# A decoder layer with 32 experts on one core: searches, expert rows, the last weights and the last outputs put into another order and other sizes

## The chip, the core and the metric

The kernel runs on one core of one Trainium2 chip. The metric is the device time of that core in microseconds (us). The kernel before took 1026.0 us, the median of three runs that lay between 1025.08 and 1026.76.

## The reference

The program computes one step of one decoder layer: 512 new prompt tokens and 8 sample tokens, 1024 columns wide, in float32. After a mixer (a short convolution, a stick-breaking attention and a memory cross-attention, joined by gates) each token goes to two of 32 experts: the best of four groups, and in it the best two of eight experts. What matters here is this last part:

```
x1 = x + sum(sigmoid(gate_logits) * branch) @ w_o
h  = rms_norm(x1, norm2)
g_idx  = argmax(h @ w_group + b_group)
top_v, top_i = top_k(e_logits of that group, 2)
gate   = softmax(top_v) * g_prob[g_idx]
for each token t and each of its experts e:
    y[t] += gate * ((silu(h[t] @ w1[e]) * (h[t] @ w3[e])) @ w2[e])
out = x1 + y
```

w1 and w3 are 1024 x 512 and w2 is 512 x 1024 for each expert, so one expert has 6.29 MB of weights and all have 201 MB. The inputs are drawn with a fixed seed, so which token goes to which expert does not change from run to run.

## The kernel before

**Stages.** Up to about 540 us the mixer runs, and the router behind it. Then the experts run one after the other, n = 0 to 31, each with a block of up to 64 rows (CAP = 64). Two experts make a pair (PAIRS = 16); an expert with more than 64 rows gets extra blocks at the end (the "over" tiles), under a branch that is taken only if there are any.

**Weights.** SyncE's queue (SP) loads them into a ring of three buffers, w_a, w_b and w_c, each with w1, w3 and w2. w1 and w3 come in halves of 1 MB along the contraction (k = 0 to 3 and 4 to 7), w2 comes whole, in 2 MB. A half is loaded when the half in the buffer has been used, which TensorE counts in the semaphore up_ps, and w2 when the down product has left it (y2_ps). SyncE goes through these waits in order.

**Rows of an expert.** The router gives a rank within its expert to each token. VectorE turns ranks into one-hot matrices, and TensorE "finds" things by products with them (find, L1391 with at_pos as the one-hot stationary operand): the token numbers of all experts' slots (find_ids), and later their gates and the scales rs2 (the reciprocal root mean squares of norm2), 64 columns. Expert 0 is treated apart: its rows come from a product of x1 with the one-hot matrix hot (hot_rows, hot_slots), so it needs no gather. For the pairs after it GpSimd gathers their rows from DRAM (gather, L770), and TensorE turns them to columns in two halves of 512 columns (turn_rows, turn_pair), each of which VectorE copies into xg_t (rows_out, semaphore xgt_sb).

**An expert on TensorE.** up_and_gate multiplies the 64 rows with w1 and w3 for k = 0 to 7, into the upper and the lower 64 partitions of one bank. VectorE scales the result by rs2 into up_sb (up_out, L2783), TensorE turns it (turn_up, L824), ScalarE makes the sigmoid and VectorE the product in three parts (act_out, L2790 and L2792), and TensorE multiplies by w2 (down, L1528). The result is split into a high and a low part in a reduced form of float32: ScalarE writes the high part times the gate (top, L2009), VectorE the rest (y_rest_out, L2797), both in two halves of 64 rows, laid so that one 128-row operand holds the high part of one column half above the rest of it. GpSimd builds one-hot matrices `spread` of 64 slots against 512 tokens (spread_block, L779), the same in both halves of the partitions. give_back (L1504) multiplies them for the four tiles of 128 prompt tokens, a pair of experts at a time, and VectorE adds the result to x1 (add_back, L2803). The 8 sample tokens go another way: ScalarE copies the first 8 rows of each result (stash), TensorE multiplies them with a small one-hot matrix few_hot once in eight experts (give_few, L1542), and VectorE adds them (add_few, L2812).

**Places that the change touches.** In expert 0's up product the search for gates and scales stands between the two halves (L1487 to L1489), and in expert 1's the search for the over tiles (L1490 to L1493). VectorE copies the former's result into slots before its first up_out:

```
                if n == 0:
                    dve.wait_ge(ids_ps, 2)
                    dve.tensor_copy(slots[:, 1:3, 0:NE], ...).then_inc(ids_ok, 1)
                    dve.wait_ge(ids_ok, 3)
                up_out(slot_rs[:, n:n + 1])
```

On VectorE a chain of small steps (L2713 to L2728) counts the extra blocks ahead of that. On GpSimd the first two spread blocks wait for ids_ok 2, the copy of the slots' token numbers. At the end TensorE gives back tile 1, tile 2, tile 0 (with x1 added by an identity product, L1588, and read out by ScalarE) and tile 3, and then the sample products of the last eight experts; SyncE stores tiles 1, 2 and 3 and half of the samples' rows, ScalarE tile 0 and the other half. Each engine runs its own program in the order in which it is written, and semaphores alone link them.

## Time and profile before

| what | value |
|---|---|
| median of three runs | 1026.0 us (1025.08 to 1026.76) |
| profiled execution, own time | 1026.13 us |
| its span in the trace | 1024.4 us |
| TensorE (PE) busy | 982.1 us, 96% of the span |
| TensorE weight loads (PEld) | 672.9 us, 66% |
| VectorE (DVE) | 583.1 us, 57% |
| ScalarE (ACT) | 351.0 us, 34% |
| GpSimd (POOL) | 164.5 us, 16% |
| bytes moved by DMA | 282.70 MB, mean 276 GB/s |
| chain that ended last | PE 61%, SPq 14%, DMA 8%, DVE 8% |

The profile is one execution, and times in it count from the span's start. The table's busy shares are means over stages that differ: the mixer moves few bytes and the experts move 201 MB of weights, so what limits the time has to be read by stretches. In a timeline row the bracket says how long the engine was idle before the instruction and what released it. "SPq" is SyncE's queue of DMA issues. A row of the kind "128*64 128x512" is a matmul of 128 partitions by 64 stationary columns against 512 moving columns.

### The profile page before, as it was taken

To read this page: it belongs to the slowest core of one execution; us is meant where nothing else is said; L and a number is where in the kernel's file an instruction comes from. 1 tells how busy PE (TensorE), PEld (TensorE's weight loads), DVE (VectorE), ACT (ScalarE), POOL (GpSimd) and SP (SyncE) were. 2 spreads that over 40 slices of the span, in tenths; PEclk is the share of its full clock that TensorE was granted. 3 is DMA by queue.
4 is the path that set the end of the run, shared out by engine and by line. 5 is a ranking of instruction groups with operands and counts; after the bars stand their busy time and mean duration, and the time that the engine had idled before them with its cause. 6 is when DMAs were issued, how large, how long until landed. Compare 5 with 4: busy or idle time off the path is not lost.

```text
span 1024.4 us, 15602 instructions
## 1 busy us (share of the span) xinstructions
PE 982.1 (96%) x6271; PEld 672.9 (66%) x6271; DVE 583.1 (57%) x1049; ACT 351.0 (34%) x536; POOL 164.5 (16%) x203
## 2 busy tenths in 40 slices
PE   7999999999998999999999899999999998898996
PEld 7999999989887888999685344443444443333333
DVE  6987446787776666443548454444444543443444
ACT  7634332265556544334221212222222212212221
POOL 3000000123416633000002111111111111110111
PEclk9999999999999999999999999999999999999999
DMA  5333631748744411951558899999999999999993
GB/s 211 115 92 104 249 104 42 250 159 312 230 164 145 128 51 60 340 186 54 205 224 332 341 420 426 428 424 426 427 425 425 429 424 426 426 428 427 427 422 133
DMA packets 52478, 282.70 MB, mean 276 GB/s; under 512 B 7702, under 2 KB 7974, under 8 KB 31928
## 3 DMA queue, kind: packets, MB, share of 16 engines
q1 hardware_dynamic: 42680, 255.88, 62.6%
q0 software_dynamic: 7392, 21.09, 6.3%
q10 hardware_dynamic: 2336, 4.74, 1.2%
q8 instruction: 51, 0.84, 0.3%
q14 instruction: 19, 0.16, 0.0%
HBM read 278.28 MB, written 7.51 MB: 279 GB/s over the span
## 4 chain that ended last, share of the span: by engine, by line
PE 61%; SPq 14%; DMA 8%; DVE 8%; issue 3%; ACT 3%; POOL 3%; POOLq 0%; DVEq 0%; ACTq 0%
PE acc_all L857 15%; PE acc_all L1484 12%; SPq L566 11%; PE acc_all L1528 6%; DMA w_b<-in_w 6%; PE acc_all L900 5%; PE acc_all L1066 4%; PE acc_all L824 4%; PE acc_all L1297 4%; PE acc_all L1504 3%; SPq L606 2%; POOL beta L456 2%; PE acc_all L1173 1%; DMA query<-q_dram 1%; POOL keep L456 1%
## 5 line engine op out<-in xcount | busy, mean ns | idle before, releaser
L857 PE MATMUL acc_all<-xn_hi,w_hi 128*128 128x260 f32 x640 | 132.4, 288 | 3.0 <-DVE gate_sb L2363 2.4
L857 PE MATMUL acc_all<-xn_hi,w_lo 128*128 128x260 f32 x640 | 128.9, 283 | 0.0
L857 PE MATMUL acc_all<-xn_lo,w_hi 128*128 128x260 f32 x640 | 128.5, 282 | 0.0
L779 POOL TENSOR_SCALAR spread<-tok_row,slots 128x512 fp32r<-128x512 f32 x32 | 49.9, 1564 | 359.9 <-PE acc_all L1504 359.8
L857 PEld LDWEIGHTS acc_all<-xn_hi,w_hi 128*128 128x128 f32 x640 | 98.9, 189 | 9.6 <-DVE gate_sb L2363 4.8
L2797 DVE SCALAR_TENSOR_TENSOR y_set<-acc_all,slots,y_set 64x512 fp32r<-64x512 f32 x64 | 48.0, 749 | 98.3 <-ACT y_set L2009 97.8
L857 PEld LDWEIGHTS acc_all<-xn_lo,w_hi 128*128 128x128 f32 x640 | 98.6, 189 | 0.0
L857 PEld LDWEIGHTS acc_all<-xn_hi,w_lo 128*128 128x128 f32 x640 | 98.5, 188 | 0.0
L2003 ACT ACTIVATE few<-acc_all,slots 8x512 f32<-8x512 f32 x64 | 43.4, 678 | 148.9 <-PE acc_all L1529 123.0
L1484 PE MATMUL acc_all<-w_b,xg_t 128*64 128x512 f32 x176 | 78.5, 594 | 5.6 <-DMA w_b<-in_w 4.9
L1997 ACT ACTIVATE gate_h<-acc_all 128x256 f32<-128x256 f32 x32 | 12.3, 383 | 201.0 <-PE acc_all L824 201.0
L1484 PE MATMUL acc_all<-w_a,xg_t 128*64 128x512 f32 x168 | 74.8, 594 | 5.3 <-DMA w_a<-in_w 5.3
L1485 PE MATMUL acc_all<-w_a,xg_t 128*64 128x512 f32 x176 | 78.6, 595 | 0.0
L1485 PE MATMUL acc_all<-w_b,xg_t 128*64 128x512 f32 x176 | 78.5, 595 | 0.0
L1504 PE MATMUL acc_all<-y_set,spread 128*128 128x512 f32 x256 | 75.8, 418 | 1.5 <-DVE y_set L2797 1.5
L2783 DVE TENSOR_SCALAR up_sb<-acc_all,slots 128x512 f32<-128x512 f32 x32 | 24.0, 751 | 90.8 <-PE acc_all L1485 90.8
L1484 PE MATMUL acc_all<-w_c,xg_t 128*64 128x512 f32 x160 | 71.1, 594 | 4.7 <-DMA w_c<-in_w 3.9
L2803 DVE TENSOR_TENSOR x<-x,acc_all 128x1024 f32<-128x1024 f32 x63 | 73.9, 1214 | 2.1 <-PE acc_all L1504 2.1
L1485 PE MATMUL acc_all<-w_c,xg_t 128*64 128x512 f32 x160 | 71.1, 594 | 0.0
L1504 PEld LDWEIGHTS acc_all<-y_set,spread 128*128 128x128 f32 x256 | 43.4, 189 | 33.1 <-issue 26.8
L1484 PEld LDWEIGHTS acc_all<-w_b,xg_t 128*64 128x64 f32 x176 | 23.4, 137 | 57.0 <-issue 47.0
L1484 PEld LDWEIGHTS acc_all<-w_a,xg_t 128*64 128x64 f32 x168 | 22.3, 137 | 54.4 <-issue 46.6
(428 smaller groups left out, 2165.4 us busy)
## 6 DMA issues: line engine op xcount, KB each, us to landing
w_b<-in_w SPq DMA_DIRECT2D x44, 1024.0 KB, 27.3
w_a<-in_w SPq DMA_DIRECT2D x43, 1024.0 KB, 26.0
w_c<-in_w SPq DMA_DIRECT2D x40, 1024.0 KB, 26.4
w_raw<-in_w_in SPq DMA_DIRECT2D x52, 512.0 KB, 3.7
w_a<-in_w SPq DMA_DIRECT2D x11, 2048.0 KB, 27.1
w_b<-in_w SPq DMA_DIRECT2D x11, 2048.0 KB, 28.3
w_c<-in_w SPq DMA_DIRECT2D x10, 2048.0 KB, 27.8
w_br<-in_w_branch SPq DMA_DIRECT2D x24, 256.0 KB, 5.2
```

The costliest lines, as they stand in the source:

```text
L566: sp.dma_start(tiles[j][:, ks, :], dram[e][:, ks, :]).then_inc(w13_ld[j][part], 16)
L779: pool.tensor_scalar(spread[n % 2][:, :], tok_row[:, :], slot_tok[:, n:n + 1], None, ALU.is_equal).then_inc(spread_ok, 1)
L824: return pe.transpose(out, in_, ident[0:k, 0:k])
L857: mm = pe.matmul(out[:, a, :], w[:, slot, k, :], x[:, k, a * HALF_TOK:(a + 1) * HALF_TOK], start=first, stop=last)
L900: mm = pe.matmul(out[:, 0:HALF_TOK], w[wp][:, kk, :], x[xp][:, kk, :], start=first and kk == 0 and s == 0, stop=kk == KH - 1 and s == 2, s ...
L1484: pe.matmul(bank(5)[0:CAP, :], lhs, up_w[:, k, :], start=(k == 0), stop=(k == KD - 1))
L1485: mm = pe.matmul(bank(5)[CAP:P, :], lhs, w3_sb[w][:, k, :], start=(k == 0), stop=(k == KD - 1))
L1504: mm = pe.matmul(bank(out + half), spread[hot][:, tok(t)], y_sets[y][:, half, :], start=first, stop=last, skip_group_check=True)
L1528: pe.matmul(bank(7)[0:CAP, :], act_t[:, c, :], w2_sb[w][:, c, 0:DE], start=(c == 0), stop=(c == CW - 1))
L2003: act.activation(few[n // QUADS % 2][half][strip:strip + NB, :], bank(7)[at, :], ACT.Copy, scale=slot_gate[at, n:n + 1]).then_inc(few_in, 1)
L2797: last = dve.scalar_tensor_tensor(out=y_sets[y][to, half, :], in0=bank(7)[at, :], scalar=gate[at, :], in1=y_sets[y][at, half, :].bitcast(F ...
L2803: dve.tensor_tensor(x1[:, t, :], x1[:, t, :], bank(2 * pair, 2), ALU.add).then_inc(back_ok, 1)
```

## The change

It has four parts, which the diff shows in the order of the program.

1. *First experts.* hot_slots makes hot tile by tile and puts the scale rs2 into it (one-hot times rs2), so that expert 0's rows come out scaled. Its up_out becomes a plain copy, and the search for gates and scales (now find_gates) moves behind expert 0's turn_up, in the place of a warm-up product; VectorE copies its result into slots behind the activation. GpSimd's first spread blocks wait for that copy (ids_ok 3 in place of 2). The search for the over tiles (find_over) moves behind expert 1's up product, and VectorE reads its result there. at_pos, pick_tok and the new few_last have other places in memory.
2. *Rows by halves.* Experts 1 and 2 wait for the two halves of their rows apart, one ahead of each half of the up product, and turn_rows(1, 1) stands inside expert 1's down product and no longer behind it.
3. *Last weights.* w1 and w3 of experts 30 and 31 come in pieces of two k (512 KB) and their w2 in two halves of 1 MB; TensorE waits for them piece by piece.
4. *Last outputs.* The last expert's result is split by one ScalarE and one VectorE instruction of full height, with the high part in one operand and the rest in the other; give_last multiplies these by products of 64 rows, alternating between the halves of the partitions. The sample products of experts 24 to 30 are done before the last give-backs (few_ps, add_last), and the last expert's samples come out of its operands by a one-hot matrix few_last of 40 columns. The tiles come in the order 2, 0, 1, 3, and SyncE stores 2, 1, 3.

```diff
-            for e in range(NE // WS * WS, NE):
-                load_expert(e, e % WS, e - WS + 1)
+            for e in (NE - 2, NE - 1):
+                j, before = e % WS, e - WS + 1
+                for k in range(0, KD, 2):
...
+                    sp.wait_ge(up_ps, 2 * before + part - 1)
...
+                        sp.dma_start(tiles[j][:, k:k + 2, :], dram[e][:, k:k + 2, :]).then_inc(done, 16)
+                sp.wait_ge(y2_ps, before)
+                sp.dma_start(w2_sb[j][:, 0:2, :], w2_d[e][:, 0:2, :]).then_inc(w2_ld[j], 16)
+                sp.dma_start(w2_sb[j][:, 2:CW, :], w2_d[e][:, 2:CW, :]).then_inc(w2_more[e], 16)
...
-            for tt in (1, 2, 3):
+            for i, tt in enumerate((2, 1, 3)):
...
-            pool.wait_ge(ids_ok, 2)
+            pool.wait_ge(ids_ok, 3)
             spread_block(0)
...
+                    elif n in (1, 2) and part == 1:
+                        pe.wait_ge(xgt_sb, 2 * (n // 2) + 2)
...
+                        if n in w13_more and k % (KD // 2) == 2:
+                            pe.wait_ge(w13_more[n][part], MORE_LD + 32)
...
-                    if n == 0 and part == 0:
-                        pe.wait_ge(dest_ok, GATED)
-                        find(at_pos, lambda m, r, c: pick_both[0:m, :, r, c, :], 2 * NE, bank(2)).then_inc(ids_ps, 1)
-                    if n == 1 and part == 0:
-                        pe.wait_ge(dest_ok, OVER_SET)
...
+            def find_gates():
+
+                pe.wait_ge(dest_ok, GATED)
+                find(at_pos, lambda m, r, c: pick_both[0:m, :, r, c, :], 2 * NE, bank(2)).then_inc(ids_ps, 1)
...
+            def give_last(t, out):
+
+                for part in range(2):
+                    for half in range(2):
+                        at = slice(CAP * half, CAP * (half + 1))
+                        mm = pe.matmul(bank(out + half), spread[1][at, tok(t)], y_sets[(NE - 1) % 3][at, part, :], start=False,
+                                       stop=(part == 1), skip_group_check=True)
                 return mm
...
+                    if n == 1 and c == 2:
+                        turn_rows(1, 1)
+                    if n in w2_more and c == 2:
+                        pe.wait_ge(w2_more[n], W2_MORE[n])
...
-                    pe.wait_ge(xgt_sb, 2 * p + 2)
+                    pe.wait_ge(xgt_sb, 2 * p + (1 if n <= 2 else 2))
...
                     warm_up(2)
+                else:
+                    find_over()
...
-                    warm_up(3)
+                    find_gates()
...
-            give_back(1, 0, before, 0, last=False)
...
-            give_back(1, 1, newest, 0, first=False).then_inc(back_ps, 1)
-            give_back(2, 1, newest, 2, first=False).then_inc(back_ps, 1)
+            give_last(2, 2).then_inc(back_ps, 1)
...
-            give_back(0, 1, newest, 5, first=False).then_inc(back_ps, 1)
+            give_last(0, 5).then_inc(back_ps, 1)
+            pe.wait_ge(hot_ok, QUADS + 2)
+            for part in range(2):
+                mm = pe.matmul(bank(4)[0:COLS + NB, :], few_last[:, :], y_sets[newest][:, part, :], start=False,
+                               stop=(part == 1), skip_group_check=True)
+            mm.then_inc(few_ps, 1)
+            give_back(1, 0, before, 0, last=False)
+            give_last(1, 0).then_inc(back_ps, 1)
             pe.wait_ge(back_ok, PIECES * (PAIRS - 1) + 1)
-            give_back(3, 0, before, 0, last=False)
-            give_back(3, 1, newest, 0, first=False).then_inc(back_ps, 1)
-            pe.wait_ge(few_ok, 2 * (NE // BATCH - 1))
-            give_few(NE // BATCH - 1)
+            give_back(3, 0, before, 2, last=False)
+            give_last(3, 2).then_inc(back_ps, 1)
...
+                    act.activation(y_sets[n % 3][:, 0, :], bank(7), ACT.Copy, scale=slot_gate[:, n:n + 1]).then_inc(top_ok, 2)
...
-                dve.tensor_tensor(hot[:, at, :], bc(hot_rank[:, at].unsqueeze(2), [P, n, CAP]),
-                                  bc(pos_low[:, :].unsqueeze(1), [P, n, CAP]), ALU.is_equal).then_inc(dest_ok, 1)
+                for r in range(r0, r1):
+                    last = dve.tensor_scalar(hot[:, r, :], pos_low[:, :], hot_rank[:, r:r + 1], rs2[:, r:r + 1], ALU.is_equal,
+                                             ALU.mult)
+                last.then_inc(dest_ok, 1)
...
                 if n == 0:
-                    dve.wait_ge(ids_ps, 2)
-                    dve.tensor_copy(slots[:, 1:3, 0:NE], bank(2)[:, 0:2 * NE].rearrange("p (a b) -> p a b", a=2)).then_inc(ids_ok, 1)
+                    dve.tensor_copy(up_sb[:, :], bank(5)).then_inc(up_ok, 1)
+                else:
                     dve.wait_ge(ids_ok, 3)
-                up_out(slot_rs[:, n:n + 1])
+                    up_out(slot_rs[:, n:n + 1])
...
                 if n == 0:
+                    dve.wait_ge(ids_ps, 2)
+                    dve.tensor_copy(slots[:, 1:3, 0:NE], bank(2)[:, 0:2 * NE].rearrange("p (a b) -> p a b", a=2)).then_inc(ids_ok, 1)
                     rows_out(0, 0)
...
+                elif n == 1:
+                    rows_out(1, 0)
+                    rows_out(1, 1)
...
+                    dve.scalar_tensor_tensor(out=y_sets[n % 3][:, 1, :], in0=bank(7), scalar=slot_gate[:, n:n + 1],
...
+            add_last(1)
             dve.wait_ge(back_ps, PIECES * (PAIRS - 1) + 1)
-            add_back(1, 0)
...
-            add_back(3, 0)
-            add_few(NE // BATCH - 1)
+            dve.wait_ge(few_ok, 2 * (NE // BATCH) - 1)
+            add_last(0)
+            for pieces, t, pair in ((3, 1, 0), (4, 3, 1)):
+                dve.wait_ge(back_ps, PIECES * (PAIRS - 1) + pieces)
+                add_back(t, pair)
```

On TensorE, expert 0 before. The names: w_first and w_a are expert 0's up weights, pick_both and at_pos the operands of the search, ident the warm-up products, L1484 and L1485 the up product, L824 the turning, L1528 the down product.

```order
L1485 MATMUL acc_all<-w_a,xg_t 64x512
L1391 MATMUL acc_all<-pick_both,at_pos 64x64 [waits dest_ok]
L1391 MATMUL acc_all<-pick_both,at_pos 64x64 x19
L1484 MATMUL acc_all<-w_a,xg_t 64x512 [waits w13_ld0b,row_sb]
L1485 MATMUL acc_all<-w_a,xg_t 64x512
...
L829 MATMUL acc_all<-ident 128x128 x2
L824 MATMUL acc_all<-ident,up_sb 128x128 [waits up_ok]
L824 MATMUL acc_all<-ident,up_sb 128x128 x3
L829 MATMUL acc_all<-ident 128x128 x3
L1528 MATMUL acc_all<-w_a,act_t 64x512 [waits actt_ok,w2_ld0]
```

The same stretch of TensorE's order after the change (L1403 is the search, L1500 and L1501 the up product, L841 the warm-up, L836 the turning, L1561 the down product):

```order
L1501 MATMUL acc_all<-w_a,xg_t 64x512
L1500 MATMUL acc_all<-w_a,xg_t 64x512 [waits w13_ld0b,row_sb]
L1501 MATMUL acc_all<-w_a,xg_t 64x512
...
L1501 MATMUL acc_all<-w_a,xg_t 64x512
L841 MATMUL acc_all<-ident 128x128 x2
L836 MATMUL acc_all<-ident,up_sb 128x128 [waits up_ok]
L836 MATMUL acc_all<-ident,up_sb 128x128 x3
L1403 MATMUL acc_all<-pick_both,at_pos 64x64 [waits dest_ok]
L1403 MATMUL acc_all<-pick_both,at_pos 64x64 x19
L1561 MATMUL acc_all<-w_a,act_t 64x512 [waits actt_ok,w2_ld0]
```

The search has left the up product and stands between the turning and the down product, in the place of three warm-up products.

On VectorE around expert 0's up_out, before (over_i is the end of the overflow chain, slots takes the search's result, up_sb is the up product's copy, act_t the activation):

```order
L2727 CAST over_i<-over_cnt 128x16 [waits dve_step]
L2728 CAST over_i<-extra_end 128x1 [waits dve_step]
L2826 COPY slots<-acc_all 128x2x32 [waits up_ps,ids_ps,acc_ld,dve_step]
L2783 TENSOR_SCALAR up_sb<-acc_all,slots 128x512 [waits ids_ok]
L2732 TENSOR_TENSOR over_tok<-over_slot,pick 128x320
L2734 TENSOR_REDUCE over_at<-over_tok 128x10 [waits dve_step]
L2790 TENSOR_TENSOR gate_h<-gate_h,acc_all 128x64 [waits sig_ok,dve_step]
L2792 TENSOR_TENSOR act_t<-gate_h,acc_all 128x64 [waits half_ok]
```

And after:

```order
L2776 CAST over_i<-over_cnt 128x16 [waits dve_step]
L2777 CAST over_i<-extra_end 128x1 [waits dve_step]
L2875 COPY up_sb<-acc_all 128x512 [waits up_ps,acc_ld,dve_step]
L2781 TENSOR_TENSOR over_tok<-over_slot,pick 128x320
L2783 TENSOR_REDUCE over_at<-over_tok 128x10 [waits dve_step]
...
L2839 TENSOR_TENSOR gate_h<-gate_h,acc_all 128x128
L2841 TENSOR_TENSOR act_t<-gate_h,acc_all 128x128 [waits half_ok]
L2887 COPY slots<-acc_all 128x2x32 [waits ids_ps]
L2821 TENSOR_TENSOR xg_t<-acc_all,norm_kp 128x512 [waits xgt_ps]
```

up_sb now waits for the up product alone, and the copy into slots, which waits for the search (ids_ps), follows the activation and stands ahead of the first half of expert 1's rows (xg_t).

On TensorE at the end, before, from the last down product on (y_set_209 and spread_207 belong to expert 30, y_set_210 and spread_208 to expert 31):

```order
L1504 MATMUL acc_all<-y_set_209,spread_207 128x512 [waits back_ok,spread_ok]
L1504 MATMUL acc_all<-y_set_209,spread_207 128x512
L1504 MATMUL acc_all<-y_set_209,spread_207 128x512 [waits back_ok]
L1504 MATMUL acc_all<-y_set_209,spread_207 128x512 x3
L1504 MATMUL acc_all<-y_set_210,spread_208 128x512 [waits rest_ok,spread_ok]
L1504 MATMUL acc_all<-y_set_210,spread_208 128x512 x3
L1588 MATMUL acc_all<-x_105,ident 128x512 x2
L1504 MATMUL acc_all<-y_set_210,spread_208 128x512 x2
L1504 MATMUL acc_all<-y_set_209,spread_207 128x512 [waits back_ok]
L1504 MATMUL acc_all<-y_set_209,spread_207 128x512
L1504 MATMUL acc_all<-y_set_210,spread_208 128x512 x2
L1542 MATMUL acc_all<-few_212,few_hot 8x512 [waits xgt_sb,few_in,few_ok]
```

And after (L1616 are the sample products of the earlier experts, L1524 give_back, L1533 give_last, L1632 the last expert's samples):

```order
L1616 MATMUL acc_all<-few_215,few_hot 8x512
L1524 MATMUL acc_all<-y_set_209,spread_207 128x512 [waits back_ok,spread_ok]
L1524 MATMUL acc_all<-y_set_209,spread_207 128x512 x3
L1533 MATMUL acc_all<-y_set_210,spread_208 128x512 [waits rest_ok,spread_ok]
L1533 MATMUL acc_all<-y_set_210,spread_208 128x512 x3
L1627 MATMUL acc_all<-x_105,ident 128x512 x2
L1533 MATMUL acc_all<-y_set_210,spread_208 128x512 x4
L1632 MATMUL acc_all<-y_set_210,few_last 40x512 [waits hot_ok]
L1632 MATMUL acc_all<-y_set_210,few_last 40x512
L1524 MATMUL acc_all<-y_set_209,spread_207 128x512 x2
L1533 MATMUL acc_all<-y_set_210,spread_208 128x512 x4
L1524 MATMUL acc_all<-y_set_209,spread_207 128x512 [waits back_ok]
```

The sample products have moved ahead of the give-backs, tile 1's part of expert 30 has moved from the first to a late place, and each give-back of expert 31 consists of four smaller products (64 rows each) where it was two.

## Rows read from the trace of the kernel before

**Rows 1.** Windows; stretch, length, busy PE, PEld, DVE, ACT, POOL, PEclk, DMA, GB/s.

```profile
900.00:996.00 96.00, 88.99 (x421) 36.15 (x422) 43.26 (x82) 19.50 (x32) 10.43 (x7) 1.00 1.01 427
```

**Rows 2.** Timeline of TensorE; start, us, what, then idle and releaser.

```profile
985.48 0.64 PE L1484 MATMUL acc_all<-w_a,xg_t 128*64 128x512 f32 x1 [0.96 <-DMA w_a<-in_w]
...
1000.15 0.64 PE L1484 MATMUL acc_all<-w_b,xg_t 128*64 128x512 f32 x1 [1.13 <-DMA w_b<-in_w]
...
1003.21 0.59 PE L1484 MATMUL acc_all<-w_b,xg_t 128*64 128x512 f32 x1
```

**Rows 3.** Windows of two stretches among the first experts.

```profile
568.00:572.00 4.00, 3.34 (x18) 1.10 (x16) 3.72 (x11) 1.36 (x2) 0.00 (x0) 1.00 0.48 131
576.00:580.00 4.00, 3.42 (x16) 0.86 (x12) 2.56 (x6) 1.36 (x2) 0.00 (x0) 1.00 0.91 292
```

**Rows 4.** Timeline of SyncE's queue, 570 to 571 us.

```profile
570.26 0.33 SPq L614 DMA_DIRECT2D w_a<-in_w  x1
```

**Rows 5.** Chain of waits, 535 to 610 us; columns: start, us, what.

```profile
557.03 1.46 PE acc_all L1391 x40
```

**Rows 6.** Timeline of TensorE, expert 0, 561 to 565 us.

```profile
561.32 0.59 PE L1484 MATMUL acc_all<-w_a,xg_t 128*64 128x512 f32 x1
...
563.20 0.75 PE L824 MATMUL acc_all<-ident,up_sb 128*128 128x128 f32 x4 [0.64 <-DVE up_sb L2783]
...
565.10 0.61 PE L1528 MATMUL acc_all<-w_a,act_t 128*64 128x512 f32 x1 [0.47 <-DVE act_t L2792]
```

**Rows 7.** Timelines of VectorE and GpSimd, 541 to 563 us.

```profile
541.38 0.24 DVE L2611 TENSOR_SCALAR pick<-e_rev,first 128x32 bf16<-128x32 f32 x1
...
542.55 0.43 DVE L2641 TENSOR_TENSOR hot<-hot_rank,pos_low 128x256 f32<-128x256 f32 x1
...
556.80 0.39 DVE L2717 COPY scan<-extra 128x32 f32<-128x32 f32 x1
...
557.13 3.13 POOL L779 TENSOR_SCALAR spread<-tok_row,slots 128x512 fp32r<-128x512 f32 x2
...
557.22 2.20 DVE L2721 TENSOR_TENSOR scan<-scan 128x32 f32<-128x32 f32 x4
559.46 0.19 DVE L2721 TENSOR_TENSOR extra_end<-scan 128x32 f32<-128x32 f32 x1
...
561.78 0.15 DVE L2728 CAST over_i<-extra_end 128x1 int32<-128x1 f32 x1
...
562.40 0.75 DVE L2783 TENSOR_SCALAR up_sb<-acc_all,slots 128x512 f32<-128x512 f32 x1
```

**Rows 8.** Windows of two stretches in which smaller pieces are loaded.

```profile
184.00:192.00 8.00, 8.00 (x71) 7.96 (x69) 7.70 (x15) 2.83 (x5) 1.08 (x2) 1.00 0.91 287
425.00:427.00 2.00, 2.00 (x19) 2.00 (x18) 0.00 (x0) 0.60 (x1) 0.00 (x0) 1.00 1.02 419
```

**Rows 9.** DMA issues, 973.2 to 974 us; KB each, median us to landing.

```profile
w_b<-in_w SPq DMA_DIRECT2D x1, 2048.0 KB, 31.6
```

**Rows 10.** Timelines of ScalarE, VectorE and SyncE's queue, 1010 to 1021 us.

```profile
1010.18 1.39 ACT L2009 ACTIVATE y_set<-acc_all,slots 64x512 fp32r<-64x512 f32 x2 [4.34 <-PE acc_all L1529]
...
1011.61 1.51 DVE L2797 SCALAR_TENSOR_TENSOR y_set<-acc_all,slots,y_set 64x512 fp32r<-64x512 f32 x2 [2.09 <-ACT y_set L2009]
...
1017.57 1.22 DVE L2803 TENSOR_TENSOR x<-x,acc_all 128x1024 f32<-128x1024 f32 x1 [1.21 <-PE acc_all L1504]
...
1020.13 0.34 SPq L641 DMA_DIRECT2D out_y_s<-x  x1
```

**Rows 11.** Timeline of TensorE, score products and sample products.

```profile
306.11 2.43 PE L1173 MATMUL acc_all<-proj 64*128 64x256 f32 x16
...
1017.46 1.04 PE L1542 MATMUL acc_all<-few,few_hot 128*8 128x512 f32 x8
```

**Rows 12.** Chain of waits, 1010 to 1018 us.

```profile
1013.27 1.15 PE acc_all L1504 x4
...
1016.14 1.41 PE acc_all L1504 x6
```

78 lines of the change are left out of this document (52 added, 26 removed).

## The prediction

> **What bounds the kernel now.** I read the stretches first. In the part where the experts run, the 16 DMA engines are busy without a break: four stretches cover 600 to 996 us, and the last of them shows a share of 1.01 at 427 GB/s [rows 1]. TensorE is busy there too, but it is the one that waits: it stands still for weights, 0.96 us at 985.48 and 1.13 us at 1000.15 for the last of them [rows 2]. So once the stream is continuous, the time is that of the bytes, and a gain can come from two places only: DMA time lost before, and what runs after the last weights have landed.
>
> Then the beginning. Between 568 and 572 us the DMA is busy 0.48 of the time at 131 GB/s, which is 4 x (1 - 131/427) = 2.8 us missing; between 576 and 580 it moves 292 GB/s, 1.3 us missing [rows 3]. The first gap ends with one transfer, expert 3's down weights, which SyncE issues at 570.26 [rows 4], when expert 0's down product has left the buffer (y2_ps). So the chain of expert 0 up to that product sets where the gap ends. In the chain of waits a search stands inside it with 1.46 us [rows 5]: it is the one between the two halves of the up product. TensorE's timeline shows what follows: the up product ends at 561.32 + 0.59 = 561.91, the turning starts at 563.20, the down product at 565.10 [rows 6].
>
> Last the end: from the landing at 1000.15 TensorE still has four of the eight k steps to do, then turning, activation, the down product, the give-backs and the stores, to 1024.4. The profiled execution took 1026.13 us for a span of 1024.4; the median of the three runs, 1026.0, lies 0.13 below it, and I take 0.13 off at the end.
>
> **The change, part by part.** *First experts.* Expert 0's rows come scaled by rs2 out of the hot matrix, so its up_out no longer needs the search for gates and scales, and find_gates moves behind the turning. TensorE's up product loses the 1.46. Against it, hot is built for four tiles by four TENSOR_SCALARs instead of one TENSOR_TENSOR of 0.43. The nearest such row is the pick of 0.24 [rows 7]; unlinked ones overlap a little, so four take about 0.8, and the chain that leads to expert 0 starts some 0.38 later. (Bounds: 0, if the wait for the logits behind them hides it, and 4 x 0.24 - 0.43 = 0.53.) The up product then ends at 561.91 - 1.46 + 0.38 = 560.83.
>
> VectorE must be free by then. Before, its chain of overflow counts ends at 561.78 + 0.15 = 561.93 [rows 7], and that alone would hide TensorE's gain. But the chain was slowed: four scan additions of 32 columns took 2.20 us and the copy ahead of them 0.39, while the same addition right behind them took 0.19 [rows 7]. Copy and four lie in the time in which GpSimd has gathered and builds spread (from 557.13). After the change spread waits for ids_ok 3, so it runs only when find_gates has been copied out, past this chain. With the four at 0.22 and the copy at 0.2 the chain is 1.3 + 0.2 = 1.5 shorter: 561.93 + 0.38 - 1.5 = 560.81. The Trainium skill ("SBUF — State Buffer", section "Terms") says that VectorE and GpSimd take a shared pair of ports as a lock for a whole instruction, and that the loser blocks. By it the scans would have waited out a spread block of about 1.56 at once; they show some 0.45 each, so the trace bears the rule out in kind, not in size.
>
> So up_out starts at about 560.9 and takes some 0.75 as before (563.20 less 562.40), the turning starts at 561.7, 1.5 earlier, and takes its 0.75 [rows 6]; find_gates runs from 562.45 to 563.8 (1.36 to 1.46), while ScalarE and VectorE make the first part of the activation (565.10 - 563.20 = 1.9 after the turning's start, 563.6). The down product starts at about 563.8: **1.3 us earlier**. From there to y2_ps the order is the same, so expert 3's w2 is issued 1.3 earlier and the gap of 2.8 shrinks by that much. Bounds: 0, if VectorE's chain stays long, and 1.3 + 1.3 = 2.6, if the loss at 576 to 580 goes as well.
>
> What the moved spread hits: VectorE's overflow places and blocks at about 564 to 568, which may grow by the same 1.5. Behind them is the second half of expert 1's rows; as expert 1's first four k steps need only the first half now, 3.45 us of matmuls cover it; without that cover up to 1.5 would fall on TensorE, not on the DMA. find_over behind expert 1's up product, and turn_rows(1, 1) inside its down product, bring TensorE further ahead in experts 1 and 2. I cost that at nothing: the DMA is the bound behind it, and TensorE only waits longer later. few_last and the other additions on VectorE at expert 1 lie in that slack.
>
> *End, smaller pieces.* The w1 and w3 halves of the last two experts come in 512 KB instead of 1 MB. From 1000.15 to 1003.21 the k steps go at 0.43 for each of their two passes [rows 2], so four take 3.45; now two are left, 1.72, provided that TensorE has done the first six by then. It has: expert 30 gains by the same split the 0.96 of its wait, so expert 31 starts some 1 us earlier, its first half ends at 997.8, and the pieces for k = 4, 5 landed 1 MB ahead, 2.45 us before 1000.15. Gain 1.72. The cost is the rate of rows of 4 KB a partition instead of 8 KB: the last 8.39 MB take 19.65 us at 427 GB/s. In 425 to 427 us, where x and w_o come in rows of 4 and 2 KB, 419 GB/s were moved [rows 8], 20.0 us, so 0.4 comes off: **1.3 us**. w2 lands 31.6 us behind its issue at 973.3 [rows 9], at 1004.9; the down product would start at about 1005 and needs the second half of w2 1.7 later. No new wait.
>
> *End, last outputs.* The last expert's two evacuations on ScalarE (1.39) and VectorE (1.51) [rows 10] become one each of full height, 0.7 and 0.75: the new y is there 1.45 earlier against the end of the down product. TensorE cannot use it all: it now does the sample products ahead (1.04 in the old place [rows 11]; 0.86 until the next may go) and four give-back matmuls at 1.41 / 6 = 0.235 [rows 12]. With two changes of shape, for which I allow 0.1 each, it is free 2.0 after the down product's end (ScalarE starts on it at 1010.18 [rows 10]), where the old give-back started 3.1 after (1013.27) [rows 12]. Behind that stand four give_last of four 64-row matmuls each. In the score products of L1173, 2560 columns of plain f32 with 64 rows, alternating between the two row halves, took 2.43 us [rows 11]; the identity products, two of 512 such columns, took 1016.14 - (1013.27 + 1.15) = 1.72 [rows 12], at which 2560 one after the other would take 4.30. So the halves run beside each other, and a give_last costs about 0.53, where one of the old form costs 0.47. TensorE's path is 4 x 0.53 + identity 1.72 + few_last 0.47 + two give-backs 0.94 + seven changes of shape at 0.09 = 5.9, so it ends 7.9 after the down product; the old one ended 7.4 after (the addition behind it starts at 1017.57 [rows 10]). But the last addition is now the 1.22 of tile 3 [rows 10], without the samples' additions behind it, so the last store, the samples' 16 KB, is issued 9.45 after the down product against 9.97 (1020.13) [rows 10]. I take **0.4 us**. Bounds: +1.0, and -1.2 if the halves do not overlap (4 x 0.41 more).
>
> Sum: 1.3 + 1.3 + 0.4 = 3.0; 1026.13 - 3.0 - 0.13 = 1023.0.
>
> **Rivals.**
> *A, the start gives nothing.* VectorE's scans take long for another reason, its chain ends at 562.3 and everything starts as before. For it: the last scan, of 0.19, lies at 559.46, while GpSimd's record runs on to 560.26 [rows 7]. Against it: nothing else differs between that one and the three before it. 1026.0 - 1.7 = 1024.3.
> *B, the stream becomes whole.* The 1.3 us at 576 to 580 go as well, the pieces cost no rate and the tail gives a little more: 2.6 + 1.72 + 0.5 = 4.8, 1021.2. Against it: a gather runs there, and the new kernel has it too.
> *C, the row halves follow each other.* Tail 1.2 later instead of 0.4 earlier: 1026.0 - 1.3 - 1.3 + 1.2 = 1024.6. Against it speaks L1173 [rows 11].
> *D, slower: the small pieces break the rate.* Everything behind the last 8.39 MB moves with them. Between 184 and 192 us, where pieces of 256 and 512 KB are loaded, 287 GB/s are moved at a share of 0.91 [rows 8], 315 at full share; at that rate the last two experts take 26.6 us, 7.0 more, and the time is 1026.0 - 1.3 - 1.72 - 0.4 + 7.0 = 1029.6. It decides below 8.39 MB / (19.65 + 3.42 us) = 364 GB/s. Against it: those loads did not stand queued ahead, and the pieces stand some 30 us ahead. The Trainium skill ("DMA: Bandwidth & Descriptors", section "Measured (HBM→SBUF, 128 partitions, SWDGE, issued from GpSimd)") says to batch DMAs to 1 MiB or more for 75% of the peak; by it, 75% of 427 would be 320 GB/s and the time about 1029. The 419 GB/s at 425 us are on the other side.
>
> **How the numbers follow.** Chances: the forecast 0.50, A 0.17, B 0.12, C 0.13, D 0.08. The time is that of the forecast, 1023.0; its own range is 1022.0 to 1024.0. The range for 8 in 10 takes in A, C and most of B: 1021.0 to 1025.2; outside lie D, A together with C, and B's lower end. About 0.2%, 2.05 us, is what a measurement of this kernel can tell from no change, so faster is below 1023.95: nine tenths of the forecast, B, and a little of A and C, 0.61. Within 0.2%: most of A and C and the rest of the forecast, 0.28. Slower: D, and A with C at its worse bound, 0.11.
>
> **What would show it.** After: the four scans at about 0.2 each, the turning of expert 0 near 561.7, expert 3's w2 issued near 569.0 and the DMA's gap about 1.5 us long. At the end: two k steps, not four, behind the last wait for weights; 415 to 427 GB/s over the last two experts; a give_last of about 0.5 us; the last store issued 9.4 to 9.5 us after the down product's end. The forecast is wrong if the distance from expert 3's w2 issue to the last landing changes by more than 1 us, since then the DMA was not the bound between.

## The result and the profile after

The changed kernel took 1021.13 us (median of six runs, 1020.09 to 1022.57), the kernel before, run beside it, 1025.82: a ratio of 0.995, 95% interval 0.994 to 0.996. It is faster, by 4.7 us where 3.0 were forecast. The time itself lies just above the lower edge of the range (1021.0), but the ratio, taken on the 1026.0 of the forecast, gives 1020.9, just below it. In three later comparisons, on other chips, the medians were 4.7, 5.4 and 5.8 us apart. So the sign and most steps held, and some 2 us were missing from the sum.

The profiled execution took 1021.91 us for a span of 1020.0. The pages show in which part the DMA changed (GB/s in 40 slices of some 25.5 us, first of the kernel before, then, with the busy tenths, of the changed one; the experts' stream begins in the 22nd):

```profile
GB/s 211 115 92 104 249 104 42 250 159 312 230 164 145 128 51 60 340 186 54 205 224 332 341 420 426 428 424 426 427 425 425 429 424 426 426 428 427 427 422 133
```

```profile
DMA  5323621748653411850667999999999999999994
GB/s 212 123 85 107 247 104 42 250 141 314 213 201 114 146 63 62 322 204 16 240 231 289 372 426 428 426 424 426 427 425 425 428 424 427 428 427 425 428 416 175
```

From slice 25 to slice 38 nothing has moved by more than 2 GB/s. In the slices ahead of them the stream begins earlier or later with the router, and that is the first thing to take out: SyncE's first issue behind the router came at 540.78 us in the kernel before and at 541.58 here, and anywhere from 539.65 to 542.22 in the 19 profiles of this study, in which all that lies ahead of it is the same code. So I compare three stages, each read from two rows of one profile: A, from that issue to the issue of expert 3's w2; B, from there to ScalarE's first instruction on the last expert's result; C, from there to the end of the span.

| kernel | A | B | C |
|---|---|---|---|
| before, two profiles | 29.48, 29.47 | 439.92, 440.39 | 14.22, 13.72 |
| changed, four profiles | 27.99 to 28.01 | 436.73 to 437.12, mean 436.90 | 13.13 to 13.38 |
| e1, rows awaited whole | 28.00 | 438.41 | 13.14 |
| e2, over search inside | 28.00 | 437.42 | 12.92 |
| e3, large pieces | 28.01 | 438.30 | 13.01 |
| e4, stores bunched | 28.00 | 436.99 | 14.26 |
| e5, GpSimd beside the scans | 28.81 | 436.87 | 13.28 |
| e6, gates' search inside | 29.37 | 436.73 | 13.20 |
| b1, before + row halves | 29.48 | 439.59 | 14.46 |
| b2, b1 + turning in the down product | 29.48 | 439.15 | 13.69 |
| b3, b2 + over search behind | 29.48 | 438.28 | 13.98 |

A differs by 0.02 between the executions of one of these kernels, B and C by up to 0.5. The change gained 1.47 in A, about 3.3 in B and about 0.8 in C (mean 14.0 of the five profiles with the old end, 13.2 of the nine with the new end as it is).

Expert 0 after the change, on VectorE (start, us, instruction; answers to [rows 7]):

```profile
557.88 0.27 DVE L2766 COPY scan<-extra 128x32 f32<-128x32 f32 x1
558.18 0.87 DVE L2770 TENSOR_TENSOR scan<-scan 128x32 f32<-128x32 f32 x4
...
561.40 0.15 DVE L2777 CAST over_i<-extra_end 128x1 int32<-128x1 f32 x1
561.68 0.69 DVE L2875 COPY up_sb<-acc_all 128x512 f32<-128x512 f32 x1
```

and on TensorE and SyncE's queue (answers to [rows 4, 6]):

```profile
562.43 0.75 PE L836 MATMUL acc_all<-ident,up_sb 128*128 128x128 f32 x4 [0.25 <-DVE up_sb L2875]
563.11 1.53 PE L1403 MATMUL acc_all<-pick_both,at_pos 8*64 8x64 f32 x40
...
569.59 0.33 SPq L617 DMA_DIRECT2D w_a<-in_w  x1
573.02 4.24 SPq L569 DMA_DIRECT2D w_b<-in_w  x4
```

The four scans fell from 2.20 to 0.87; the up product's copy follows the count chain at once; the search fills the time in which TensorE would wait for the activation. The last row is new in the argument: it is expert 4's first w1 and w3, 3.43 us behind expert 3's w2. Before, it stood 4.32 behind (574.58 - 570.26), and TensorE had waited for VectorE's second half of the rows ahead of expert 1's up product:

```profile
570.89 0.64 PE L1484 MATMUL acc_all<-w_b,xg_t 128*64 128x512 f32 x1 [0.66 <-DVE xg_t L2772]
...
574.58 5.69 SPq L566 DMA_DIRECT2D w_b<-in_w  x4
```

At the end, on TensorE (the last wait for weights, then the products behind the last down product; answers to [rows 2, 11, 12]):

```profile
998.34 0.64 PE L1500 MATMUL acc_all<-w_b,xg_t 128*64 128x512 f32 x1 [0.54 <-DMA w_b<-in_w]
...
1006.55 1.05 PE L1616 MATMUL acc_all<-few,few_hot 128*8 128x512 f32 x8
1007.53 1.19 PE L1524 MATMUL acc_all<-y_set,spread 128*128 128x512 f32 x4
1008.65 0.73 PE L1533 MATMUL acc_all<-y_set,spread 64*128 64x512 f32 x4
1009.32 1.98 PE L1627 MATMUL acc_all<-x,ident 128*128 128x512 f32 x4
1011.23 0.74 PE L1533 MATMUL acc_all<-y_set,spread 64*128 64x512 f32 x4
```

and on ScalarE, VectorE and SyncE's queue (answers to [rows 10]):

```profile
1006.71 0.69 ACT L2074 ACTIVATE y_set<-acc_all,slots 128x512 fp32r<-128x512 f32 x1 [4.40 <-PE acc_all L1562]
1007.43 0.75 DVE L2909 SCALAR_TENSOR_TENSOR y_set<-acc_all,slots,y_set 128x512 fp32r<-128x512 f32 x1 [1.44 <-ACT y_set L2074]
...
1010.75 5.89 SPq L651 DMA_DIRECT2D out_y_p<-x  x3
1016.68 0.39 SPq L653 DMA_DIRECT2D out_y_s<-x  x1
```

The last store is issued 1016.68 - 1006.71 = 9.97 us behind the down product, no earlier than the 9.95 of [rows 10] (1020.13 - 1010.18); and yet C is shorter.

### The profile page after: what moved, and what is told of

Read it like the earlier page. It is cut to its first block, busy times and chain, and to the rows that moved or that the text cites. A ratio compares the mean times of both kernels' runs of the same rounds, so it can differ in the third digit from the quotient of the medians.

```text
span 1020.0 us, 15627 instructions
## 1 busy us (share of the span) xinstructions
PE 984.8 (97%) x6275; PEld 674.3 (66%) x6275; DVE 582.3 (57%) x1054; ACT 349.4 (34%) x533; POOL 168.4 (17%) x203
## 4 chain that ended last, share of the span: by engine, by line
PE 59%; SPq 18%; DVE 7%; DMA 6%; POOL 4%; issue 3%; ACT 2%; POOLq 0%; DVEq 0%; ACTq 0%
PE acc_all L869 15%; SPq L569 14%; PE acc_all L1500 11%; PE acc_all L1561 6%; PE acc_all L912 5%; PE acc_all L1078 4%; PE acc_all L1309 4%; PE acc_all L836 4%; PE acc_all L1524 3%; DMA w_c<-in_w 3%; SPq L609 3%; POOL beta L459 2%; DMA w_b<-in_w 2%; POOL vals L711 1%; DMA query<-q_dram 1%
## 5 line engine op out<-in xcount | busy, mean ns | idle before, releaser
L1500 PE MATMUL acc_all<-w_b,xg_t 128*64 128x512 f32 x176 | 78.4, 594 | 3.5 <-DMA w_b<-in_w 3.5
L1500 PE MATMUL acc_all<-w_a,xg_t 128*64 128x512 f32 x168 | 74.6, 594 | 5.0 <-DMA w_a<-in_w 5.0
L1501 PE MATMUL acc_all<-w_b,xg_t 128*64 128x512 f32 x176 | 78.4, 594 | 0.0
L1501 PE MATMUL acc_all<-w_a,xg_t 128*64 128x512 f32 x176 | 78.2, 594 | 0.0
L1500 PE MATMUL acc_all<-w_c,xg_t 128*64 128x512 f32 x160 | 71.2, 594 | 5.3 <-DMA w_c<-in_w 5.3
L1524 PE MATMUL acc_all<-y_set,spread 128*128 128x512 f32 x248 | 73.6, 417 | 0.0
L1501 PE MATMUL acc_all<-w_c,xg_t 128*64 128x512 f32 x160 | 71.3, 594 | 0.0
L1524 PEld LDWEIGHTS acc_all<-y_set,spread 128*128 128x128 f32 x248 | 41.9, 189 | 30.9 <-issue 25.6
L1500 PEld LDWEIGHTS acc_all<-w_b,xg_t 128*64 128x64 f32 x176 | 23.6, 137 | 55.3 <-issue 46.9
L1500 PEld LDWEIGHTS acc_all<-w_a,xg_t 128*64 128x64 f32 x168 | 22.5, 137 | 54.3 <-issue 48.1
```

Of the source, the lines that this page charges most:

```text
L1500: pe.matmul(bank(5)[0:CAP, :], lhs, up_w[:, k, :], start=(k == 0), stop=(k == KD - 1))
L1501: mm = pe.matmul(bank(5)[CAP:P, :], lhs, w3_sb[w][:, k, :], start=(k == 0), stop=(k == KD - 1))
L1524: mm = pe.matmul(bank(out + half), spread[hot][:, tok(t)], y_sets[y][:, half, :], start=first, stop=last, skip_group_check=True)
```

## The experiments

Times are device medians beside the kernel before, with the ratio's interval; verdicts rest on the stages of the table, since the router's shift is as large as what is looked for. Each experiment was profiled once, so a step of B or C under 0.5 us is not told from the spread.

**e1, rows awaited whole.** The first two waits go back:

```diff
-                    elif n in (1, 2) and part == 1:
-                        pe.wait_ge(xgt_sb, 2 * (n // 2) + 2)
...
-                    pe.wait_ge(xgt_sb, 2 * p + (1 if n <= 2 else 2))
+                    pe.wait_ge(xgt_sb, 2 * p + 2)
```

> The changed kernel, but experts 1 and 2 wait for both halves of their rows ahead of their up product, as before. Theory 1 (a second wait for TensorE): the DMA's dip at 576 to 580 us of the kernel before came from expert 4's first w1 and w3 halves, which SyncE issues only when expert 1 has done the first half of its up product; that half ran 0.85 us earlier in the changed kernel beyond the 1.47 that the search gave. Then expert 1's up product begins when the second half of its rows is there, about 0.9 us later, and the time goes up by 0.5 to 1.0 us against the changed kernel's 1021.1. Theory 2 (the gather made the dip, and the waits by halves only let TensorE run ahead): no change, within 0.3 us.

Measured: 1023.24 us, ratio 0.9974 (0.9963 to 0.9986); B 438.41, 1.5 more than the changed kernel, above theory 1's bound. TensorE waits again, and expert 4's weights are issued 4.61 us behind expert 3's w2:

```profile
570.76 0.64 PE L1498 MATMUL acc_all<-w_b,xg_t 128*64 128x512 f32 x1 [0.95 <-DVE xg_t L2819]
...
569.85 0.33 SPq L617 DMA_DIRECT2D w_a<-in_w  x1
574.46 0.80 SPq L569 DMA_DIRECT2D w_b<-in_w  x2
```

The windows 6 to 10 us behind expert 3's w2 issue (columns as in [rows 1]), of the kernel before, of e1 and then of the changed kernel:

```profile
576.26:580.26 4.00, 3.16 (x16) 0.85 (x12) 2.56 (x5) 1.36 (x2) 0.00 (x0) 1.00 0.93 301
```

```profile
575.85:579.85 4.00, 4.00 (x55) 2.40 (x52) 0.75 (x1) 0.00 (x0) 0.00 (x0) 1.00 0.95 319
```

```profile
575.59:579.59 4.00, 3.37 (x52) 2.30 (x49) 1.32 (x4) 0.38 (x1) 0.00 (x0) 1.00 0.96 397
```

The dip is back with the wait, though GpSimd issues the gather at the same distance behind expert 3's w2 in both (4.13 us in e1, 4.15 in the changed kernel). It was a second wait of the DMA for TensorE.

**e2, over search inside.** find_over stands again between the halves of expert 1's up product:

```diff
                     mm.then_inc(up_ps, 1)
+                    if n == 1 and part == 0:
+                        find_over()
...
-                else:
-                    find_over()
```

> The changed kernel, but the search for the over tiles stands again between the two halves of expert 1's up product. The first half's issue is not touched, the second half of expert 4's w1 and w3 and its w2 are issued about 1.45 us later. Theory 1 (the DMA waits for TensorE only where the queue runs empty, and it holds 2 MB, 4.9 us, at that place): 0 to 0.4 us more than 1021.1. Rival (every us that TensorE gains in experts 1 and 2 is a us of the time): 1.4 us more.

Measured: 1022.8 us, 0.9968 (0.9957 to 0.9979); B 437.42, 0.5 more, which agrees with theory 1 within the spread of B. The rival's 1.4 is not excluded: the profiled execution, 1020.52 us, was the shortest of eleven, and the median ratio lies 0.002 above those of the changed kernel (0.9941 to 0.995), some 2 us. Expert 5's first weights are issued 18.82 us behind expert 3's w2 here and 17.87 in the changed kernel, and the window 16 to 20 us behind that issue shows 372 GB/s where the changed kernel has 429. So this search, left inside, costs time at a second place of the same kind; how much stays open, between 0.5 and some 2 us.

**e3, large pieces.** The loads of experts 30 and 31 and their waits are those of before:

```diff
-            for e in (NE - 2, NE - 1):
...
+            for e in range(NE // WS * WS, NE):
+                load_expert(e, e % WS, e - WS + 1)
```

> The changed kernel, but the weights of experts 30 and 31 come in 1 MB halves and a whole w2, as before. Theory 1 (two k steps fewer behind the last landing, 1.72, against a lower rate of the small pieces, 0.5): 1.2 us more than 1021.1. Rival (the small pieces cost no time on the DMA): 1.7 us more. Rival (they cost as much as they bring): no change.

Measured: 1022.61 us, 0.9965 (0.9952 to 0.9977); B 438.30, 1.4 more: between the first two. The last landing comes 428.21 us behind expert 3's w2 issue (997.50 - 569.29) and 428.75 in the changed kernel (998.34 - 569.59), so the small pieces cost about 0.5, and the two k steps of 0.86 that they save outweigh it.

**e4, stores bunched.** Tile 2's store waits for tile 1:

```diff
-                sp.wait_ge(back_ok, PIECES * (PAIRS - 1) + i + 1)
+                sp.wait_ge(back_ok, PIECES * (PAIRS - 1) + max(i, 1) + 1)
```

> The changed kernel, but tile 2's store waits until tile 1 is also done, so that three of the four stores follow each other as they did before. Nothing on the compute engines moves. Theory 1 (the end is set by the stores' drain, four times 512 KB at about 400 GB/s, and the changed kernel gained by spreading them): about 1.2 us more than 1021.1, since the data of tiles 2, 1 and 3 then drain from 1016.0 on. Rival (the end is set by the last store's issue): no change, within 0.3 us.

Measured: 1022.1 us, 0.9964 (0.9949 to 0.9978); C 14.26, 1.0 more, and no instruction of the compute engines has moved against the down product (the last store is issued 10.03 us behind it, against 9.97). The stores' data, first in the kernel before (1016 to 1021.5 us), then in the changed one, last in e4:

```profile
1016.00:1021.50 5.50, 2.50 (x15) 1.03 (x13) 2.85 (x4) 1.02 (x1) 0.00 (x0) 1.00 0.96 377
```

```profile
1011.50:1013.00 1.50, 1.50 (x10) 0.61 (x8) 0.34 (x1) 1.00 (x1) 0.00 (x0) 1.00 0.86 350
1013.00:1014.00 1.00, 1.00 (x7) 0.54 (x6) 0.62 (x2) 0.03 (x1) 0.00 (x0) 1.00 0.06 16
1014.00:1018.50 4.50, 1.01 (x6) 0.30 (x4) 2.17 (x2) 0.00 (x0) 0.00 (x0) 1.00 0.90 352
```

```profile
1013.00:1014.50 1.50, 1.04 (x6) 0.30 (x4) 1.39 (x2) 0.00 (x0) 0.00 (x0) 1.00 0.89 345
1014.50:1019.00 4.50, 0.00 (x0) 0.00 (x0) 0.81 (x1) 0.00 (x0) 0.00 (x0) 0.63 0.91 358
```

Before, four stores of 512 KB follow each other for 5.5 us. After, the first has drained before the others come, and those three take 4.5 us. In e4 all four follow each other again, for 6.0 us, and end later. C's gain is that, shown by taking it away alone.

**e5, GpSimd beside the scans.** spread itself cannot stand early, since at_pos now lies in its memory; two blocks of its size take its old place:

```diff
+            pool.wait_ge(ids_ok, 2)
+            for extra in range(2):
+                pool.tensor_scalar(few[0][1][:, :], tok_row[:, :], slot_tok[:, extra:extra + 1], None, ALU.is_equal
+                                   ).then_inc(beside, 1)
...
             pool.wait_ge(ids_ok, 3)
```

> The changed kernel, but GpSimd makes two blocks of the size of spread (128 x 512, into memory that is not used yet) right behind its second gather, at the place where spread stood before, and its real spread blocks behind them. Theory 1 (VectorE's scans took 2.2 us because GpSimd worked beside them): the copy and the four scans go from 0.27 + 0.87 to about 0.39 + 2.2 us again, VectorE reaches expert 0's up_out 1.2 us later, expert 3's w2 is issued 1.2 us later (29.2 us behind the router, not 28.0), and the time goes up by 1.0 to 1.2. Rival (another reason): scans and time as in the changed kernel, within 0.3 us.

Measured: 1022.33 us, 0.9952 (0.9937 to 0.9966); A 28.81, 0.8 more:

```profile
558.44 0.39 DVE L2772 COPY scan<-extra 128x32 f32<-128x32 f32 x1
558.86 1.32 DVE L2776 TENSOR_TENSOR scan<-scan 128x32 f32<-128x32 f32 x4
...
560.70 0.98 DVE L2778 TENSOR_TENSOR over_who<-steps,extra_end 128x512 f32<-128x512 f32 x1
```

The cause is shown: the copy, the scans and over_who (0.69 without GpSimd) stretch. But the chain grew by 0.9 only, and before it was 1.46 longer than after. The single additions, read in short windows, show where the rest lies; first the four of the kernel before, then two of e5:

```profile
557.22 0.65 DVE L2721 TENSOR_TENSOR scan<-scan 128x32 f32<-128x32 f32 x1
557.91 0.19 DVE L2721 TENSOR_TENSOR scan<-scan 128x32 f32<-128x32 f32 x1
558.13 0.62 DVE L2721 TENSOR_TENSOR scan<-scan 128x32 f32<-128x32 f32 x1
558.79 0.63 DVE L2721 TENSOR_TENSOR scan<-scan 128x32 f32<-128x32 f32 x1
```

```profile
558.86 0.65 DVE L2776 TENSOR_TENSOR scan<-scan 128x32 f32<-128x32 f32 x1
559.54 0.19 DVE L2776 TENSOR_TENSOR scan<-scan 128x32 f32<-128x32 f32 x1
```

An addition is not slowed a little each time: it takes 0.19, as without GpSimd, or it stands some 0.45 longer. Before, three of the four did so, in e5 only the first; two times 0.44 is the difference between 2.20 and 1.32. Why GpSimd's blocks hit three there and one here stays open; e5's write few in plain f32, where spread is written in the reduced form.

**e6, gates' search inside.** find_gates stands again between the halves of expert 0's up product:

```diff
                     mm.then_inc(up_ps, 1)
+                    if n == 0 and part == 0:
+                        find_gates()
...
-                    find_gates()
+                    warm_up(3)
```

> The changed kernel, but the search for gates and scales stands again between the halves of expert 0's up product (and the warm-up product behind the turning); spread stays late, hot stays scaled. Theory 1 (TensorE's up product and VectorE's count chain ended within 0.1 us of each other before, so that either alone holds expert 0 back): the up product ends 1.46 us later, expert 3's w2 is issued 1.2 to 1.45 us later, time 1.0 to 1.4 us more. Rival (VectorE alone held it): no more than 0.3 us.

Measured: 1021.93 us, 0.9955 (0.9941 to 0.997); A 29.37, 1.36 more, theory 1. (The median is only 0.4 above the changed kernel's on the same chip, which its interval does not tell from 1.4.) Now TensorE is the late one:

```profile
560.03 0.15 DVE L2779 CAST over_i<-extra_end 128x1 int32<-128x1 f32 x1
561.76 0.69 DVE L2877 COPY up_sb<-acc_all 128x512 f32<-128x512 f32 x1 [1.58 <-PE acc_all L1501]
```

Of A's 1.47, e6 takes back 1.36 and e5 0.80: the slowed scans alone would have hidden much of the gain, and the search in its old place nearly all of it.

**b1, b2, b3: the moves of experts 1 and 2, put one after the other into the kernel before.** b1 has expert 1's waits by halves, b2 also turn_rows(1, 1) inside expert 1's down product, b3 also the over search behind the up product (lines of the three edits):

```diff
+                    elif n == 1 and part == 1:
+                        pe.wait_ge(xgt_sb, 2)
...
+                    if n == 1 and c == 2:
+                        turn_rows(1, 1)
...
+                else:
+                    pe.wait_ge(dest_ok, OVER_SET)
```

> The kernel before with one edit: expert 1 waits for the first half of its rows ahead of its up product and for the second half ahead of k = 4. Theory 1 (the dip at 576 to 580 us is a second wait of the DMA for TensorE): expert 1's up product follows expert 0's down product at once, 0.66 us or more earlier, expert 4's first w1 and w3 halves are issued about 0.9 us earlier (3.4 us behind expert 3's w2, not 4.3), the dip goes, from 240 and 365 GB/s to about 400, and the stretch from expert 3's w2 issue to the last expert's result shrinks from 439.9 by 1.0 to 1.3 us; time 1.0 to 1.3 us under the kernel before. Theory 2 (the gather makes the dip): the dip stays, no change within 0.3 us.

> The kernel of b1_before_row_halves, and turn_rows(1, 1) stands inside expert 1's down product and no longer behind it. In b1 the dip of the DMA at 576 us went, but the stretch from expert 3's w2 issue to the last expert's result fell by 0.33 us only (439.92 to 439.59), and the DMA dipped to 365 and 369 GB/s behind the issue of expert 5's first halves, 19.66 us behind expert 3's w2. Theory 1 (the loss is set by the issue that comes latest against the queue, a maximum and not a sum): with the turning inside the down product expert 5's first halves are issued 18.8 us behind expert 3's w2, that dip goes too, and the stretch falls to 438.5 to 438.9; time about 1.0 under b1's and 1.0 to 1.4 under the kernel before. Rival (the dips are not what sets the stretch): 439.5 as in b1.

> The kernel of b2_before_halves_and_turn, and the search for the over tiles stands behind expert 1's up product, its result read at expert 1, as in the changed kernel: so the kernel before with all that moves TensorE ahead in experts 1 and 2, and nothing else. The stretch from expert 3's w2 issue to the last expert's result was 439.92 before, 439.59 in b1 and 439.15 in b2. Theory 1 (these moves together made the gain that the prediction put at nothing): 438.3, which is the changed kernel's 436.9 and the 1.4 that the small pieces bring; expert 5's first halves issued 17.9 us behind expert 3's w2. Rival (the rest of that gain comes from another part, such as the late spread blocks or the smaller pieces): 439.0 or more.

Measured: b1 1025.29 us, 0.9991 (0.9982 to 1.0), B 439.59; b2 1026.05, 0.9996 (0.9987 to 1.0005), B 439.15; b3 1024.37, 0.9984 (0.9971 to 0.9997), B 438.28. b1 missed: its first dip went, as theory 1 said, and B fell by 0.33 only. The windows of b1, 6 to 10 and 16 to 20 us behind expert 3's w2 issue:

```profile
575.35:579.35 4.00, 3.15 (x19) 1.41 (x16) 1.73 (x3) 1.45 (x3) 0.00 (x0) 1.00 0.97 401
585.35:589.35 4.00, 4.00 (x20) 1.43 (x22) 2.39 (x7) 1.39 (x3) 0.97 (x1) 1.00 0.94 367
```

A later issue had become the late one: expert 5's first weights, 19.66 us behind expert 3's w2. In b2 they are issued at 18.81, as expected, and B falls by 0.44 where 0.7 to 1.1 were expected; the second dip (340 GB/s there) stays. In b3 they come at 17.88, both dips are gone, and B is 438.28 where 438.3 was expected. Its queue and windows:

```profile
570.44 0.33 SPq L614 DMA_DIRECT2D w_a<-in_w  x1
573.88 4.25 SPq L566 DMA_DIRECT2D w_b<-in_w  x4
584.88 0.33 SPq L606 DMA_DIRECT2D w_b<-in_w  x1
588.32 0.81 SPq L566 DMA_DIRECT2D w_c<-in_w  x2
```

```profile
576.44:580.44 4.00, 3.37 (x52) 2.29 (x49) 1.33 (x4) 0.38 (x1) 0.00 (x0) 1.00 0.97 406
586.44:590.44 4.00, 4.00 (x22) 1.39 (x20) 2.44 (x7) 1.23 (x2) 0.00 (x0) 1.00 1.05 433
```

So the three moves are worth 1.6 or 2.1 us together, by the one or the other profile of the kernel before. The steps don't add: 0.3, 0.4 and 0.9 put in one by one, of which the first two are no larger than the spread of B, and 1.5 for the halves alone when they are taken out of the whole. That is how it looks when several issues are late and the latest decides; the exact size of b2's step is not explained.

**e8, e9, e10, e12: another end.** The identity products cost TensorE 1.91 us. In e8 VectorE adds tile 0 itself; in e9 expert 30's part of tile 0 also moves behind the last expert's tile 2; in e10, and again in e12, the last two k of w1 and w3 also come apart (lines of the edits):

```diff
-            for half in range(2):
-                pe.matmul(bank(5 + half), ident[:, :], x1[:, 0, half * DE:(half + 1) * DE], start=False, stop=False,
...
+            dve.tensor_tensor(x1[:, 0, :], x1[:, 0, :], bank(5, 2), ALU.add).then_inc(tail_ok, 1)
...
+                for k, n_k in ((0, 2), (2, 2), (4, 2), (6, 2)) if e == NE - 2 else ((0, 2), (2, 2), (4, 2), (6, 1), (7, 1)):
```

> The changed kernel, but at the end VectorE adds tile 0 straight from TensorE's result, behind tile 2, in place of the identity products (1.91 us on TensorE) and ScalarE's copy. Theory 1 (TensorE's row of products sets the last stores): TensorE ends 1.9 us earlier; VectorE then adds four tiles in a row and is the bound, tile 3 done about 1.3 us earlier, stores 1.3 us earlier, and the time falls by 1.0 to 1.5 us against the changed kernel. Rival (the drain of the stores sets the end): the stores come closer together, four times 1.3 us from tile 2's issue on, and at most 0.5 us is gained.

> The changed kernel with VectorE adding tile 0 (no identity products, no ScalarE copy), and TensorE gives back expert 30's part of tile 0 behind the last expert's tile 2. Theory 1: tile 2 is given back 0.5 us earlier, all behind it too, stores start 0.5 us earlier and drain without a break: 0.7 to 1.0 us less than the changed kernel. Rival (VectorE's row of additions, 6.3 us, and a drain of 5.2 us leave nothing): within 0.3 us of the changed kernel.

> The kernel of e9_tail_reordered, and the last two k of expert 31's w1 and w3 come apart, in 256 KB each. Theory 1 (one k step of 0.86 us less behind the last landing, against a little lower rate): the stretch from expert 3's w2 issue to the last expert's result falls from 437 by 0.5 to 0.9 us, time 0.5 to 0.9 under e9. Rival (pieces with rows of 2 KB break the rate): 0.5 us more than e9.

> The kernel of e10_last_k_apart again, beside the changed kernel on one chip, to tell the two apart. Theory 1: from the router to the end 1.5 to 2.0 us less than the changed kernel (476.3 against 478.2 in the profiles so far), the median time by as much. Rival (that difference is one execution's): within 0.5 us.

Measured, medians, with the changed kernel on the same chip in brackets: e8 1021.13 (1021.53), e9 1019.07 (1020.88), e10 1019.18 (1020.88), e12 1019.76 (1021.08). e8: the last store is issued 8.32 us behind the down product, 1.65 earlier, but C is 12.82, only 0.4 shorter: its rival, the drain, holds. e9: C 12.81, again 0.4 less, where 0.7 to 1.0 were expected. e10 and e12: B 436.22 and 436.08, 0.7 to 0.8 less, as expected, but e10's median is 0.1 above e9's, where 0.5 to 0.9 less were expected; C 12.07 and 13.24. In e12's profile A was 29.03, a us lost ahead of expert 0 that no other profile shows, so that the stretch from the router to the end did not fall there as expected. The last version's eleven runs have a median of 1019.57, ten of the changed kernel beside them 1020.98; its ratios to before are 0.9933 (0.992 to 0.9947) and 0.9936 (0.9923 to 0.9948), those of the changed kernel beside them 0.9945 (0.9931 to 0.9959) and 0.9941 (0.9927 to 0.9954). It is faster than the kernel before; that it beats the changed one by its 1.4 us is likely, not settled, since the intervals overlap.

**The two kernels again.** Three more profiles of the changed kernel and one more of the kernel before stand in the table.

> The changed kernel itself, run on the chip of the kernels beside it, to have its time and its stages there. All theories: about 1021 us, 4.4 to 5.0 below the kernel before; the stages (router to expert 3's w2 issue 28.0 us, from there to the last expert's result 437.1, from there to the end 13.0 to 13.3) as in its first profile.

> The kernel before itself, profiled a second time, to have the spread of its stages. All theories: router to expert 3's w2 issue 29.5, from there to the last expert's result 439.9, from there to the end 14.2 us, each within 0.3 us.

Measured: 1021.53 us beside 1026.23, 0.9946 (0.9933 to 0.996), later 1020.88 and 1021.08; the kernel before against itself 1.0001 (0.9991 to 1.0012). A repeats; B of the kernel before was 0.5 longer and C 0.5 shorter than in its first profile, where 0.3 was expected at most.

## Why the prediction was right and wrong

1. *The start* came out near its sums. hot for four tiles took 0.98 instead of 0.43 and put expert 0 back by 0.28 (0.38 taken); the count chain got 1.46 shorter (1.5); the turning starts 1.57 earlier and expert 3's w2 is issued 1.47 earlier (1.3). Rival A falls: e5 brings one long addition back, 0.65 where it takes 0.19 without GpSimd. The three long ones of the kernel before stood 0.43 to 0.46 over the 0.19 (the 0.45 of the prediction), the second of the four not at all. That TensorE had to be cleared is shown by e6 (1.36 of the 1.47 goes), and that VectorE had to be, by e5 (0.80).
2. *The moved spread* cost nothing: over_pos, at the end of VectorE's row there, starts 29.2 us behind the router instead of 30.4.
3. *Rows by halves and the over search, costed at nothing: the step that failed.* The working said that the DMA is the bound behind the first gap and that TensorE only waits longer later. b3 shows 1.6 or 2.1 us for these moves (438.28 against 439.92 and 440.39), which is most of what the sum of 3.0 lacked. The rows were there: 292 GB/s between 576 and 580 us in [rows 3]. I put that dip to the gather that runs there and let rival B (the whole stream, 1021.2) hang on it; the next issue of SyncE, 574.58 us, waiting on expert 1's first half, was not read. Up to expert 5's first weights, issued at 590.82, the rate falls behind late issues (301 GB/s behind expert 4's in the kernel before, 367 and 340 around expert 5's in b1 and b2), so the DMA is not yet the bound, and a gain on TensorE is a gain of the time there. Rival B comes nearest to the result, by its first mechanism too. That its number fits so well is partly luck: it left out the rate that the pieces cost and the second dip.
4. *Smaller pieces*: 1.4 in e3 (1.3), the rate's loss about 0.5 (0.4). Rival D falls: 980 to 998 us of the changed kernel, mostly pieces of 512 KB that stood queued ahead, still show 410 GB/s, 96% of the 427 of [rows 1]. The Trainium skill ("DMA: Bandwidth & Descriptors", section "Measured (HBM→SBUF, 128 partitions, SWDGE, issued from GpSimd)") asks for transfers of 1 MiB or more for 75% of the peak, measured on transfers that GpSimd issues; on SyncE's queue this trace shows more than that with smaller ones:

```profile
980.00:998.00 18.00, 17.35 (x80) 6.64 (x76) 7.30 (x13) 4.83 (x8) 0.00 (x0) 1.00 0.99 410
```

5. *Last outputs*, 0.4 forecast, 0.8 measured, by a mechanism that the step did not have. TensorE's path was sized too short: it ends 8.32 us behind the down product, not 7.9 (a give_last with the change of shape behind it 0.67, for which the sum has 0.53 + 0.09; the identity products 1.91 rather than 1.72), and the last store is issued no earlier (the old distance is 9.95, not the 9.97 of the prediction). The end was counted from the last issue, while the stores' drain sets it (e4, e8). Rival C falls all the same: four 64-row products in 0.67 overlap, since at the 0.235 of [rows 12] one after the other would take 0.94.
6. The warning that the distance from expert 3's w2 issue to the last landing must not change by more than 1 us was the right one: it went from 1000.15 - 570.26 = 429.89 to 428.75, although the small pieces had lengthened it.
